# Convolution accumulators moved to SBUF, and one block's sample taps moved from TensorE to VectorE

**Profile.** How to read it: one execution, slowest core, us unless ns; L and a number is a source line. 1 busy time by engine, 2 the same in 40 slices (tenths; PEclk the granted TensorE clock), 3 DMA queues, 4 the chain that set the end, 5 groups by cost and what they waited for, 6 DMA issues and landing times.

```text
span 1310.8 us, 15792 instructions
## 1 busy us (share of the span) xinstructions
PE 1282.5 (98%) x6218; PEld 1083.0 (83%) x6219; DVE 1002.6 (76%) x1054; ACT 805.0 (61%) x822; POOL 154.5 (12%) x173
## 2 busy tenths in 40 slices
PE   7999999999999999999999999999999999999996
PEld 7997888888888997887788888888888888888885
DVE  5997533333336798789988889889888888888895
ACT  6583433322234575568777777777777777777772
POOL 1581200000001474310000000000000000000120
PEclk9999999999999999999999999999999999999998
DMA  9335796334242125599999999999999999999991
GB/s 306 116 115 185 293 410 211 128 128 128 97 140 76 66 68 203 177 404 389 392 396 388 393 396 386 376 392 384 389 370 387 392 364 394 385 369 376 392 388 55
DMA packets 180704, 373.73 MB, mean 285 GB/s; under 512 B 7172, under 2 KB 60868, under 8 KB 180630
## 3 DMA queue, kind: packets, MB, share of 16 engines
q1 hardware_dynamic: 169062, 336.31, 70.5%
q0 software_dynamic: 9344, 34.26, 6.8%
q10 hardware_dynamic: 2224, 2.18, 0.5%
HBM read 345.89 MB, written 26.82 MB: 284 GB/s over the span
## 4 chain that ended last, share of the span: by engine, by line
PE 91%; DVE 4%; DMA 3%; ACT 2%; issue 1%; SPq 0%; ACTq 0%; DVEq 0%
PE ps L356 28%; PE ps L358 28%; PE ps L357 28%; PE ps L1816 2%; DVE w_lo L333 2%; PE ps L1615 1%; DMA raw<-in_moe_w_down 1%; DMA raw<-in_moe_w_gate 1%; ACT w_hi L685 1%; PE ps L1496 1%; PE ps L1566 1%; DMA ext<-in_norm_mix 0%; PE ps L1762 0%; PE ps L1647 0%; PE ps L1523 0%
## 5 line engine op out<-in xcount | busy, mean ns | idle before, releaser
L333 DVE TENSOR_TENSOR w_lo<-raw,w_hi 128x2048 fp32r<-128x2048 f32 x306 | 698.9, 2290 | 129.7 <-ACT w_hi L685 75.4
L685 ACT ACTIVATE w_hi<-raw 128x2048 fp32r<-128x2048 f32 x264 | 505.9, 1918 | 146.1 <-PE ps L358 126.9
L356 PE MATMUL ps<-w_hi,xT_hi 128*128 128x512 f32 x704 | 279.8, 397 | 0.5 <-DVE xT_lo L1127 0.5
L358 PE MATMUL ps<-w_hi,xT_lo 128*128 128x512 f32 x704 | 274.9, 390 | 0.0
L357 PE MATMUL ps<-w_lo,xT_hi 128*128 128x512 f32 x704 | 274.2, 389 | 0.0
L358 PEld LDWEIGHTS ps<-w_hi,xT_lo 128*128 128x128 f32 x704 | 132.1, 188 | 28.7
L356 PEld LDWEIGHTS ps<-w_hi,xT_hi 128*128 128x128 f32 x704 | 132.2, 188 | 26.5 <-DVE xT_lo L1127 0.7
L357 PEld LDWEIGHTS ps<-w_lo,xT_hi 128*128 128x128 f32 x704 | 132.4, 188 | 26.1
L356 PE MATMUL ps<-w_hi,a_hi 128*128 128x512 f32 x360 | 141.5, 393 | 0.0
L358 PE MATMUL ps<-w_hi,a_lo 128*128 128x512 f32 x360 | 140.3, 390 | 0.0
L357 PE MATMUL ps<-w_lo,a_hi 128*128 128x512 f32 x360 | 140.1, 389 | 0.0
(11 more groups left out here) (209 smaller groups left out, 1495.3 us busy)
## 6 DMA issues: line engine op xcount, KB each, us to landing
raw<-in_moe_w_down SPq DMA_DIRECT2D x88, 1024.0 KB, 8.2
raw<-in_moe_w_gate SPq DMA_DIRECT2D x80, 1024.0 KB, 8.2
raw<-in_moe_w_up SPq DMA_DIRECT2D x80, 1024.0 KB, 8.2
x_rows<-ext POOLq DMA_DIRECT2D x6, 2048.0 KB, 25.4
raw<-in_w_in SPq DMA_DIRECT2D x11, 1024.0 KB, 7.6
raw<-in_dense_w_gate SPq DMA_DIRECT2D x11, 1024.0 KB, 5.5
raw<-in_dense_w_up SPq DMA_DIRECT2D x11, 1024.0 KB, 5.3
raw<-in_dense_w_down SPq DMA_DIRECT2D x11, 1024.0 KB, 5.8
```

The source lines that it names most:

```text
L333: dve.tensor_tensor(slot(w_lo, s), slot(raw, s), slot(w_hi, s).bitcast(F32), ALU.subtract)\
L356: pe.matmul(out, lh, rh, start=start, stop=False)
L358: return pe.matmul(out, ll, rh, start=False, stop=stop)
L685: act.activation(slot(w_hi, s), slot(raw, s), ACT.Copy).then_inc(hi_ready[s], 1)
```

**Starting point.**

| what | value |
|---|---|
| time, median of 3 runs | 1313.67 us (1313.38 to 1313.91) |
| profiled execution: span | 1310.8 us |
| TensorE matmul busy | 1282.5 us (98%) |
| TensorE weight load busy | 1083.0 us (83%) |
| VectorE busy | 1002.6 us (76%) |
| ScalarE busy | 805.0 us (61%) |
| GpSimd busy | 154.5 us (12%) |
| chain that ended last | TensorE 91%, VectorE 4%, DMA 3%, ScalarE 2% |
| the same chain, L1816 (`conv_samples`) | 2% of the span |
| granted TensorE clock, 33 to 130 us | 1.00 |

**Computes.**

```python
def rms_norm(x, g): return x * rsqrt(mean(x*x) + EPS) * g

def conv_group(a_hist, a_new, conv_w, conv_b, ln_g, ln_b):
    ext = concatenate([a_hist, a_new], axis=1)            # 30 rows of history, then the new ones
    y = depthwise_conv(ext, conv_w)                        # 31 taps, 512 channels, 'VALID'
    y = silu(layer_norm(y + conv_b, ln_g, ln_b))
    return y, ext[:, -30:]

def mixer_layer(x, ...):
    u = rms_norm(x, norm_g) @ w_in                         # 1024 -> 1536
    a = u[..., :512] * sigmoid(u[..., 512:1024])           # the gate
    c, new_conv = conv_group(conv_hist, a, ...)
    z, new_pool = pool_group(pool_hist, u[..., 1024:], ...) # causal means over 2, 4, 8, 16 frames
    return x + concatenate([c, z]) @ w_out, new_conv, new_pool

def trunk(x, ...):                                         # DEPTH = 2
    for l in range(2):
        x, ... = mixer_layer(x, ...)
        h = rms_norm(x, norm_ffn[l])
        x = x + (swiglu(h, dense...) if l == 0 else moe_swiglu(h, ...))   # d_ff 2816; top 2 of 8 experts
    return rms_norm(x, norm_final), ...
# inputs: x_prompt (1, 256, 1024), x_sample (8, 16, 1024), weights in float32
```

**Change tried.**

- VectorE's accumulators lie in SBUF (`acc`, over the fourth slot of raw weights), for samples and prompt; the bias goes into the first tap. ScalarE's copies from PSUM to SBUF fall away, but for block 3's samples.
- The sample taps of block 2 are made by VectorE; TensorE keeps those of block 3, and ScalarE makes 31 diagonals in a layer instead of 62.
- VectorE's order is new: blocks 0 and 1 whole (samples and prompt), then the gates of blocks 2 and 3, then block 2's sample taps alternating with prompt taps of blocks 2 and 3, then the other prompt taps.
- TensorE waits for all four gates before its taps, which now stand ahead of the states' transposes.
- The load of the second weight tile of the channel mixer waits for the last normalized rows (`c_lo`), since its slot holds the accumulators; ScalarE splits that tile later.

```diff
@@ -71,8 +70,7 @@
 
 
 CST_STORES = sum(max(n, 1) for pooled, _, n in STATES if not pooled)
-CONV_STEPS = 2 * TAPS + NCB * TAPS
-PAIR_STEPS = CONV_STEPS - 4
+CONV_STEPS = 3 * TAPS + NCB * TAPS
 
 
 def pst_stores(b):
@@ -158,11 +156,11 @@
+        acc = place("acc", NCB * TOK, offset=at["raw"] + 3 * TILE * 4)
...
-        diag = [place("diag2", 32 * P, offset=at["w_hi"] + 2 * TILE * 4),
-                place("diag3", 32 * P, offset=at["w_lo"] + 2 * TILE * 4)]
+        diag = place("diag", 32 * P, offset=at["w_lo"] + 2 * TILE * 4)
@@ -240,19 +238,21 @@
         def streams(ap):
             return ap.rearrange("p (s t) -> p s t", t=DSEQ)
 
+        def acc_sample(c):
+            return acc[:, c * P:(c + 1) * P]
+
+        def acc_prompt(c):
+            return acc[:, NCB * P + c * SEQ:NCB * P + (c + 1) * SEQ]
+
         def y_sb(i, c):
 
+            return acc_sample(c) if i == 0 else acc_prompt(c)[:, (i - 1) * P:i * P]
+
+        def y_all(i):
+
             if i == 0:
-                return cext(c)[:, CHIST + SEQ:CHIST + SEQ + P]
-            o = LN_ROWS + c * SEQ + (i - 1) * P
-            return ext[:, o:o + P]
-
-        def y_all(i):
-
-            if i == 0:
-                four = ext[:, 0:NCB * CEXT].rearrange("p (c t) -> p c t", t=CEXT)
-                return four[:, :, CHIST + SEQ:CHIST + SEQ + P]
-            four = ext[:, LN_ROWS:LN_ROWS + NCB * SEQ].rearrange("p (c t) -> p c t", t=SEQ)
+                return acc[:, 0:NCB * P].rearrange("p (c t) -> p c t", t=P)
+            four = acc[:, NCB * P:].rearrange("p (c t) -> p c t", t=SEQ)
             return four[:, :, (i - 1) * P:i * P]
 
         def ln_psum(i):
@@ -592,12 +592,13 @@
                 for i in range(NST):
                     store(l, i)
                 sp.wait_ge(S["stc_stored"], 16 * CST_STORES * (l + 1))
-                if l == 0:
-                    for kind in "gu":
-                        sp_tile(sp, dense, kind, 0, 0)
-                else:
-                    for kind in ("g0", "g1"):
-                        sp_expert_tile(sp, MAIN[0], 0, kind)
+                for i in range(2):
+                    if i:
+                        sp.wait_ge(S["c_lo"], NTB * (l + 1))
+                    if l == 0:
+                        sp_tile(sp, dense, "gu"[i], 0, 0)
+                    else:
+                        sp_expert_tile(sp, MAIN[0], 0, f"g{i}")
                 if l == 0:
                     sp_dense(sp, dense)
 
...
@@ -793,15 +793,14 @@
                     act.activation(p_sample(g, PHIST, DSEQ), streams(ps[:, bank, SEQ:TOK]), ACT.Copy)\
                        .then_inc(S["p_done"], 1)
 
-                diagonals(0, 0, 10)
-
+                diagonals(0, 10)
                 copy_state(0)
                 copy_state(1)
-                diagonals(0, 10, TAPS)
+                diagonals(10, 16)
                 sigmoid(2)
                 copy_state(2)
                 sigmoid(3)
-                diagonals(1, 0, TAPS)
+                diagonals(16, TAPS)
 
                 act.wait_ge(S["stp_stored1"], 16 * (l + 1) * pst_stores(1))
                 act.dma_start(pool_w[:, :].rearrange("p (g d) -> p g d", g=NCB),
@@ -835,11 +834,9 @@
                 make_hi(act, WOUT_SLOT[2], GEN_WOUT[l][2])
                 make_hi(act, WOUT_SLOT[3], GEN_WOUT[l][3])
 
-                act.wait_ge(S["conv_a_done"], l + 1)
-                act.wait_ge(S["pe_conv_done"], 2 * l + 2)
-                for c in range(NCB):
-                    ins = act.activation(y_sb(0, c), ps[:, 3, c * P:(c + 1) * P], ACT.Identity, bias=bias(c))
-                ins.then_inc(S["y_ready"], 1)
+                act.wait_ge(S["pe_conv_done"], l + 1)
+                act.activation(acc_sample(3), ps[:, 3, 3 * P:4 * P], ACT.Identity, bias=bias(3))\
+                   .then_inc(S["y_ready"], 1)
                 for g in range(NCB):
                     act.wait_ge(S["z_done"], 4 * l + g + 1)
                     if g == 3:
@@ -847,28 +844,19 @@
                     act.activation(a_hi[:, (4 + g) * TOK:(5 + g) * TOK], ps[:, Z_BANK[g], 0:TOK], ACT.Copy,
                                    scale=prm[:, C_PS + 4 * l + g:C_PS + 4 * l + g + 1]).then_inc(S["z_hi"], 1)
                 gain_silu(0)
-                for i in range(2):
+
+                def early_hi(i):
                     if l == 0:
                         act_ffn_tile(act, dense, "gu"[i], 0)
                     else:
                         expert_hi(act, MAIN[0], i)
-                act.wait_ge(S["y_blk"], NTB * l + 1)
-                act.activation(ext[:, LN_ROWS:LN_ROWS + SEQ], ps[:, 4, 0:SEQ], ACT.Identity, bias=bias(0))
-
-                def prompt_y(c):
-                    o = LN_ROWS + c * SEQ
-                    src = ps[:, 5, 0:SEQ] if c == 3 else ps[:, 2, (c - 1) * SEQ:c * SEQ]
-                    return act.activation(ext[:, o:o + SEQ], src, ACT.Identity, bias=bias(c))
-                act.wait_ge(S["conv_step"], CONV_STEPS * l + PAIR_STEPS)
-                prompt_y(1)
-                prompt_y(2)
-                act.wait_ge(S["conv_step"], CONV_STEPS * (l + 1))
-                prompt_y(3).then_inc(S["y_ready"], 1)
+                early_hi(0)
                 act_square(act, n + 1, 0)
                 normalize(1)
                 normalize(2)
                 gain_silu(1)
                 gain_silu(2)
+                early_hi(1)
                 if l == 0:
                     act_hT(act, n + 1, 0)
                     act_square(act, n + 1, 1)
@@ -1033,14 +1021,14 @@
                         if j >= end:
                             continue
                         if sample:
-                            o, src = streams(ps[:, 3, c * P:(c + 1) * P]), c_sample(c, j, DSEQ)
+                            o, src = streams(acc_sample(c)), c_sample(c, j, DSEQ)
                         else:
-                            o = (ps[:, 4, 0:SEQ], ps[:, 2, 0:SEQ], ps[:, 2, SEQ:2 * SEQ], ps[:, 5, 0:SEQ])[c]
-                            src = cext(c)[:, j:j + SEQ]
+                            o, src = acc_prompt(c), cext(c)[:, j:j + SEQ]
                         col = C_CW + (l * TAPS + j) * NCB + c
                         w = prm[:, col:col + 1]
                         if j == 0:
-                            ins = dve.tensor_scalar(o, src, w, None, ALU.mult)
+                            ins = dve.tensor_scalar(o, src, w, prm[:, C_CB + 4 * l + c:C_CB + 4 * l + c + 1],
+                                                    ALU.mult, ALU.add)
                         else:
                             dve.wait_ge(S["conv_step"], turn[c, sample])
                             ins = dve.scalar_tensor_tensor(out=o, in0=src, scalar=w, in1=o, op0=ALU.mult, op1=ALU.add)
@@ -1222,22 +1210,20 @@
 
                 dve.wait_ge(S["gated"], 4 * l + 2)
                 dve.wait_ge(S["hist_ready"], 2 * NCB * (l + 1))
-                conv(l, (0, True, 0, TAPS), (1, True, 0, TAPS), (0, False, 0, TAPS))
+                conv(l, (0, True, 0, TAPS), (0, False, 0, TAPS), (1, True, 0, TAPS), (1, False, 0, TAPS))
+                gated(l, 2)
+                gated(l, 3)
+                dve.wait_ge(S["gated"], 4 * l + 4)
+                for t in range(0, TAPS - 1, 2):
+                    conv(l, (2, True, t, t + 1), (2, False, t // 2, t // 2 + 1))
+                    conv(l, (2, True, t + 1, t + 2), (3, False, t // 2, t // 2 + 1))
+                conv(l, (2, True, TAPS - 1, TAPS))
                 dve.wait_ge(S["conv_step"], steps[0])
                 dve.sem_inc(S["conv_a_done"], 1)
-
-                dve.wait_ge(S["st_copied"], NST * l + 2)
-                conv(l, (1, False, 0, 3))
-                gated(l, 2)
-                dve.wait_ge(S["gated"], 4 * l + 3)
-                conv(l, (1, False, 3, 7), (2, False, 0, 4))
-                gated(l, 3)
-                dve.wait_ge(S["gated"], 4 * l + 4)
-                dve.wait_ge(S["st_copied"], NST * l + NPST)
-                three = lambda t, n: conv(l, (1, False, 7 + t, 7 + t + n), (2, False, 4 + t, 4 + t + n), (3, False, t, t + n))
-                three(0, 14)
+                two = lambda t, n: conv(l, (2, False, 15 + t, 15 + t + n), (3, False, 15 + t, 15 + t + n))
+                two(0, 3)
                 moments(l, 0)
-                three(14, 1)
+                two(3, 1)
                 shift(l, 0)
                 for g in range(NCB):
                     dve.wait_ge(S["z_hi"], 4 * l + g + 1)
...
@@ -1808,18 +1792,21 @@
 
                 pe.wait_ge(S["st_copied"], NST * l + NPST)
 
-                def conv_samples(i):
-                    c = 2 + i
-                    pe.wait_ge(S["gated"], 4 * l + c + 1)
+                def conv_samples():
+                    pe.wait_ge(S["gated"], 4 * l + 4)
                     for j in range(TAPS):
-                        pe.wait_ge(S["diag_ready"], (2 * l + i) * TAPS + j + 1)
-                        ins = pe.matmul(streams(ps[:, 3, c * P:(c + 1) * P]), diag[i][:, j * P:(j + 1) * P],
```

(30 more changed lines are left out.)

**Outcome.** New time over old: 1.067, so slower.

The changed kernel takes 1402.2 us (1401.2 to 1403.5) against 1313.6 us before: 1.067 times as long, with a 95% interval of 1.066 to 1.069, or 88.6 us more. The forecast was 1338 us: the direction was right, the size was not.

A forecast was written before the change was run, and what follows sets the result against it. TensorE and VectorE's 186 convolution steps a layer run side by side, with TensorE carrying the end. 1313.7 + 22 (order, both layers) + 2.5 (late tile, TensorE's restart) = 1338 us, range 1326 to 1347.

The forecast's parts named there:

- steps stay 0.26 and 0.39 us: VectorE's convolution steps: moving sums to SBUF brings no gain; 128-column steps stay 0.26 us, 256-column steps 0.39.
- a fixed part of 0.13 us: VectorE's steps: time beyond 1.04 ns a column, put at 0.125 us for steps before and 0.13 for SBUF-only operations.
- The new order: Convolution stage: gates behind 124 VectorE steps, at 79.9 us; TensorE idles ten microseconds; third block's sample taps end at 100.
- The order's price: End of each layer's convolution stage: second transposes start at 122 us, not 111.2; 11 us a layer, 22 in all.
- 2.5 us for the late tile and for TensorE's restart: Second weight tile's load waits for the last normalized rows, and TensorE restarts after idling: about 2.5 us added.
- The other side: Convolution stage: SBUF cuts the fixed part by 0.08 us, 185 steps give back 15 us; 1306 us; faster given 0.10.

**Why the prediction was wrong in size.**

**The main cause of the measured loss.** With its sums in SBUF, VectorE shares something with GpSimd that it did not use with its sums in PSUM, and the two exclude each other for whole instructions. That costs 42.9 of the 88.6 us, net of the copies that it saves: with the new order and the late tile kept but the sums back in PSUM the kernel took 1359.3 us, and with the sums in SBUF but GpSimd's work left out 1360.9, against 1402.2. The marks are in layer 0: four first taps took 13.3 us beside GpSimd's splitting of weight tiles, and 1.25 without it; 63 sums took 30.9 us beside GpSimd's windows, and 21.4 without them. The other two parts are the order with the moved taps, 26.7 us, shown alone at 1340.2 us, and the load of the second weight tile that has to wait, 20.4 us alone and 19.2 on top of the order.

**The step that failed: "steps stay 0.26 and 0.39 us".** The prediction asked whether SBUF makes a step cheaper and said no. That was right, but it was made to answer too much. From SBUF-only rows I took a fixed part of 0.13 us, and 120 sums in SBUF took 39.6 us, 0.33 each, as before; measured alone, sums in either memory start 0.40 us apart. But I took a step's time as a property of the step alone. With GpSimd at work, steps in SBUF lasted up to 4.7 us, and 63 of them took 30.9 us in place of 21.4. I had priced the operand's memory by duration alone and never set VectorE's timeline beside GpSimd's, which was at work for 13.8 us from 36.2 us and again for 26 us from 62.2 in the kernel before.

**The new order: gates at 79.9, TensorE idle for ten microseconds, sample taps done at 100.** The mechanism was right. With the sums in PSUM, VectorE had the last gate at 79.4 and the sample taps at 99.4 us, and TensorE waited 9.2 us for the gates. In the changed kernel collisions moved this to 92 and 123 us.

**The order's price: 11 us in each layer, 22 in all.** Right mechanism, term somewhat small: the order with the moved taps measured 26.7 us alone. In layer 0 the first dense turn came 14.0 us later (154.3 instead of 140.25). The forecast started the first transposes when the taps were done; in the kernel with sums in PSUM ScalarE's copies, 1.15 us, stand between. In the kernel with the order alone TensorE came back from its waits at a granted clock of 0.76 (80 to 100 us) and 0.91 (100 to 130), and its matmuls were busy about 6.9 us longer for it: 1275.3 us, where the kernel before less the two runs of taps gives 1268.4. So the lower clock by itself is larger than the 4.7 us by which the term was short.

**2.5 us for the late tile and for TensorE's restart.** Mis-sized by eight times, and no working was given for it. The late tile alone, added to the kernel before, cost 20.4 us (1333.5 us). It is a serial chain, load 5.5, high half 1.9, low half 2.3 us in layer 0, that starts only once the last normalized rows are split. In layer 0 the tile's low half stands ahead of VectorE's work for the next token block, in layer 1 its high half stands ahead of ScalarE's copy for the router, so TensorE waited 6.7 and 6.9 us. The restart was no small thing either: with the same 6218 matmuls TensorE was busy 6.5 us longer, and sixteen router products behind the wait took 3.55 us instead of 1.68, at a granted clock of 0.50. In the changed kernel as a whole the lower clock made the matmuls about 12.4 us longer.

**The other side: a faster step would give 1306 us.** No such gain was seen in any run; only the first tap from SBUF to SBUF looked faster (0.32 us a step, against 0.45 to PSUM with GpSimd at work beside it), and there are seven in a layer.

Three things stay open: what took back a part of the lower clock and of the copies, so that the order exceeded its forecast by only 4.7 us; how much of the 26.7 us is the order and how much the moved taps; and how the hardware picks who is next. The runs show the pattern, not the mechanism.

**What to carry to other kernels.**

Before an accumulator moves from PSUM to SBUF, set VectorE's timeline beside GpSimd's: a sum whose second input lies in SBUF (not one whose output does), and a first tap from SBUF to SBUF, wait for GpSimd's running operation, here 4.7 us for one of 128x2048, while GpSimd starves as long as such steps come without a break. A buffer laid over a prefetch slot has a price of its own: follow the load that must wait for it through every engine's order up to the consumer, here 20 us. And where an engine's results are needed by another, count the steps ahead of them in the new order before anything else; that sum was right to within 5 us. And count a long wait of TensorE with the lower clock behind it: for the late tile these were 13.4 and 6.5 us.

**What the runs showed of the hardware that I had not expected.**

- The direction of the lock-out depends on who is in. In an unbroken stream of sums in SBUF, a GpSimd operation of 4.6 us lasted 18.5 us, to the end of the stream, and VectorE lost nothing. One step in PSUM among eight, or one step that waits for its predecessor, let GpSimd in (eight operations in 6.8 to 7.7 us instead of 20.4); then the two took turns and each sum lasted 0.94 us instead of 0.48. In the kernel a GpSimd addition of 0.64 us lasted 28.2 us in this way.
- A sum whose second input is in PSUM and whose output is in SBUF does not collide (0.47 us beside GpSimd); with the second input in SBUF and the output in PSUM it does (4.72 us).
- A first tap from SBUF to SBUF, with a single tensor input, collides as well (4.65 us); alone it starts every 0.32 us, where sums start every 0.40.
